# Another order of the SBUF regions: fp32r operands at one remainder to 512 bytes

### What does this kernel compute?

```python
def _swiglu(x, w_gate, w_up, w_down):
    return (jax.nn.silu(x @ w_gate) * (x @ w_up)) @ w_down
...
    z = x @ w_in                       # mixer: all projections of x at once
...
    merged = (gate[:, :, 0] * (y_mla @ w_br_mla)
              + gate[:, :, 1] * (y_mlstm @ w_br_mlstm)
              + gate[:, :, 2] * (y_ret @ w_br_ret))
    return merged @ w_out
...
    for l in range(DEPTH):
        x = _layer_norm(DN_ALPHA * x + 0.5 * _swiglu(x, ffn1_w_gate[l], ...), ln1_g[l], ln1_b[l])
        mix = _hybrid_mixer(x, positions, w_in[l], ...)
        x = _layer_norm(DN_ALPHA * x + mix, ln2_g[l], ln2_b[l])
        x = _layer_norm(DN_ALPHA * x + 0.5 * _swiglu(x, ffn2_w_gate[l], ...), ln3_g[l], ln3_b[l])
```

### Which lines change?

The order of the allocations changes; no tile changes its size and no instruction is added or removed. `r_rows`, `r_y`, `r_b`, `r_qk`, `r_rq` and `r_rk`, whose sizes are multiples of 512 bytes, now follow `xf` directly, so all of them have the remainder of the ring, `xpair` and `xf`. `r_u2` (22656 bytes, 128 over a multiple of 512) comes after them, then `r_mv`, then the small tiles. The unused tile `pause` goes away.

```diff
     xf = sb("xf", [P, KC, SEQ])
+
+
+    r_rows, r_y, r_b, r_qk, r_rq, r_rk = (region(n) for n in (5120, 24576, 15360, 8192, 4096, 4096))
+    r_u2, r_mv = region(22656), region(4096)
     stats = sb("stats", [P, TT, 2, 6])
...
     a_col = sb("a_col", [P, TT, HEADS])
-    pause, warm = sb("pause", [P, 1]), sb("warm", [P, 1])
-
-
-    r_u2, r_rows, r_y, r_b = region(22656), region(5120), region(24576), region(15360)
-    r_qk, r_mv, r_rq, r_rk = region(8192), region(4096), region(4096), region(4096)
+    warm = sb("warm", [P, 1])
     assert at[0] <= nc.sbuf_top, (at[0], nc.sbuf_top)
```

### Where does the old version spend its time?

How to read it: one execution, slowest core, us unless ns; L and a number is a source line. 1 busy time by engine, 2 the same in 40 slices (tenths; PEclk the granted TensorE clock), 3 DMA queues, 4 the chain that set the end, 5 groups by cost and what they waited for, 6 DMA issues and landing times.

```text
span 1338.4 us, 19320 instructions
## 1 busy us (share of the span) xinstructions
PE 1325.7 (99%) x8369; PEld 1190.4 (89%) x8369; DVE 931.4 (70%) x1010; ACT 654.5 (49%) x670; POOL 69.1 (5%) x59
## 2 busy tenths in 40 slices
PE   8999999999999999999999999999999999999998
PEld 8888889998999988888898888899889999988886
DVE  6566577999965666555675555879999656665555
ACT  5444447584543354444454444546746443544442
POOL 0397000000000000000000000000000000000000
PEclk9999999999999999999999999999999999999999
DMA  8755555533455555555555555546334555455552
GB/s 287 240 189 189 189 185 162 190 119 102 143 173 189 179 169 189 189 189 188 166 181 189 190 189 190 164 159 198 118 116 146 178 183 187 158 189 189 189 189 95
DMA packets 180340, 234.84 MB, mean 175 GB/s; under 512 B 7905, under 2 KB 154977, under 8 KB 180129
## 3 DMA queue, kind: packets, MB, share of 16 engines
q1 hardware_dynamic: 179872, 231.78, 52.8%
q0 software_dynamic: 240, 1.71, 0.4%
q10 hardware_dynamic: 144, 0.13, 0.1%
HBM read 232.56 MB, written 1.05 MB: 175 GB/s over the span
## 4 chain that ended last, share of the span: by engine, by line
PE 94%; DVE 3%; ACT 2%; issue 0%; DMA 0%; DVEq 0%
PE ps L1412 21%; PE ps L1401 21%; PE ps L1325 10%; PE ps L1327 10%; PE ps L1326 10%; PE ps L1400 9%; PE ps L1390 5%; PE ps L1404 1%; DVE wlo L804 1%; PE ps L1347 1%; PE ps L1359 1%; PE ps L1581 1%; ACT whi L506 1%; PE ps L1599 1%; PE ps L1619 1%; PE ps L1629 1%
## 5 line engine op out<-in xcount | busy, mean ns | idle before, releaser
L804 DVE TENSOR_TENSOR wlo<-raw,whi 128x2048 fp32r<-128x2048 f32 (+1 forms) x218 | 491.9, 2273 | 171.3 <-ACT whi L506 171.0
L506 ACT ACTIVATE whi<-raw 128x2048 fp32r<-128x2048 f32 (+1 forms) x218 | 413.0, 1896 | 250.0 <-DMA raw<-ffn_w_gate 108.2
L1401 PE MATMUL ps<-xpair,whi 128*128 128x512 f32 x1216 | 422.1, 396 | 0.0
L1400 PE MATMUL ps<-xpair,wlo 128*128 128x256 f32 x1064 | 296.7, 279 | 0.0
L1325 PE MATMUL ps<-xpair,whi 128*128 128x256 f32 (+1 forms) x928 | 265.8, 286 | 0.0
L1327 PE MATMUL ps<-xpair,wlo 128*128 128x256 f32 (+1 forms) x928 | 262.5, 283 | 0.0
L1326 PE MATMUL ps<-xpair,whi 128*128 128x256 f32 (+1 forms) x928 | 262.5, 283 | 0.0
L1401 PEld LDWEIGHTS ps<-xpair,whi 128*128 128x128 f32 x1216 | 220.3, 188 | 42.6
L1400 PEld LDWEIGHTS ps<-xpair,wlo 128*128 128x128 f32 x1064 | 200.6, 189 | 6.9
L1326 PEld LDWEIGHTS ps<-xpair,whi 128*128 128x128 f32 (+1 forms) x928 | 177.2, 191 | 1.3 <-issue 1.0
L1325 PEld LDWEIGHTS ps<-xpair,whi 128*128 128x128 f32 (+1 forms) x928 | 177.3, 191 | 1.2 <-DVE wlo L804 0.5
(11 more groups left out here) (231 smaller groups left out, 1657.0 us busy)
## 6 DMA issues: line engine op xcount, KB each, us to landing
raw<-w_in SPq DMA_DIRECT2D x60, 1024.0 KB, 5.1
raw<-ffn_w_down SPq DMA_DIRECT2D x44, 1024.0 KB, 4.8
raw<-ffn_w_gate SPq DMA_DIRECT2D x43, 1024.0 KB, 5.2
raw<-ffn_w_up SPq DMA_DIRECT2D x43, 1024.0 KB, 5.2
raw<-w_br SPq DMA_DIRECT2D x12, 1024.0 KB, 5.0
raw<-w_out SPq DMA_DIRECT2D x8, 1024.0 KB, 4.9
raw<-mla_w_uq SPq DMA_DIRECT2D x4, 576.0 KB, 3.9
raw<-mla_w_ukv SPq DMA_DIRECT2D x2, 1024.0 KB, 4.9
```

Source lines behind the costliest of these rows:

```text
L506: act.activation(whi[:, n % RING, 0:size_of(n)], raw[:, n % RING, 0:size_of(n)], ACT.Copy).then_inc(w_hi, 1)
L804: dve.tensor_tensor(w_low(n), raw[:, n % RING, 0:size_of(n)], whi[:, n % RING, 0:size_of(n)].bitcast(F32), ALU.subtract).then_inc(w_lo, 1)
L1400: pe.matmul(ps[:, bank, 0:SEQ], wl[:, kk, cols], xhi[:, kk, :], start=False, stop=False)
L1401: last = pe.matmul(ps[:, bank, :], wh[:, kk, cols], xpair[:, kk, :, :], start=kk == 0, stop=kk == KC - 1)
```

### How long did it take before?

| What | Value |
|---|---|
| Median of the runs | 1340.91 us |
| The profiled execution, its span | 1340.68 us, 1338.4 us |
| TensorE matmul, busy | 1325.7 us, 99% of the span |
| VectorE, ScalarE, busy | 931.4 us, 654.5 us |
| TensorE's share of the chain that ended last | 94% |
| Mean granted TensorE clock | 0.999 |
| Matmuls x by `whi`, 512 columns (L1401), by `wlo`, 256 columns (L1400) | 1216, 1064 |
| Matmuls of the mixer's projections (L1325 to L1327, 256 columns) | 3 x 912 |
| Matmuls with `hhi`/`hlo` and `hhi_last`/`hlo_last` (L1412, 512 columns) | 960, 96 |
| Matmuls with `yhi`/`ylo` (L1325 to L1327, 256 columns) | 576 |
| Matmuls with `mhi`/`mlo` (L1412, 512 columns) | 192 |

### Faster or slower?

The kernel needs nearly the same time, 0.15% less.

The median is 1339.12 us (22 runs) against 1341.13 us before: a ratio of 0.9985, 95% interval [0.9978, 0.9991]. The kernel became 2.0 us faster. The forecast was 1341.3 us, 0.4 us above the 1340.91 us that it started from.

What follows compares the result with a forecast made beforehand. The matrix engine was taken as the bound, busy 1325.7 of 1338.4 us. A 0.8 us gain against a loss of 1.2 to 1.5 us summed to about half a microsecond more: 1341.3 us, range 1338.0 to 1344.5.

Steps and rivals of the forecast that it cites:

- The down product: Feed-forward matmuls with hhi and hlo, 1,056 of 512 columns; one every 229 ns with hhi, predicted not to change.
- the value projection: Product of xpair and weights, already at equal remainders; its 231 ns suggested that equal remainders do not pay.
- The output product: Output projection with mhi, 192 matmuls at 233 ns; at 229 ns they would give back 0.8 us.
- The branch product: Products with yhi, 576 matmuls of 256 columns at 118 ns; at 120 to 120.5 they lose 1.2 to 1.5 us.
- The x products: Matmuls with xpair, most of the work; they read and write what they did, so no change was expected.
- The way to a slower kernel: The down product falls from 229 to mhi's 233 ns, 4.6 us; with the branch's 1.5, 1347 us; chance of slower 0.17.
- A faster kernel: Needs overhead to shrink in the x products too, through less collision with VectorE and ScalarE; chance of faster 0.13.

### Why was the prediction wrong, and where it was right?

**The main cause.** The down product's matmuls start every 227 ns instead of 229 once the hidden activations, their stationary operand, lie at the weights' remainder to 256 bytes. Over 1,056 matmuls this gives the 2.0 us (1.85 and 0.19 by the intervals of the trace) that the kernel gained. With these tiles alone put back 64 bytes below, the kernel took 1341.21 us, like the 1341.13 of before and unlike the 1339.12 of after.

**The step that failed.** The prediction said that equal remainders would not help the down product, since a product that already had them, the value projection, took 231 ns. That was a mis-sized term: no change in place of -2.0 us. The 231 came from one row that merges eight matmuls of the kernel before: (2.01 - 0.39) / 7. Seven of the eight intervals that begin in it were held at 228 to 236 ns. The next row of the same product in the same trace gives (1.98 - 0.39) / 7 = 227 ns:

```profile
204.97 1.98 PE L1390 MATMUL ps<-whi,xpair 128*128 128x512 f32 x8
```

Against 227 ns, 229 is worth 1,056 times 1.9 ns or 2.0 us. So the merged row showed a slow stretch and not the interval that equal remainders give. Its operands did not move: after the change the row reads 1.98 us, but with hhi alone 256 bytes above, where the down product keeps its 227 ns, it takes 2.00 us. VectorE wrote x and ScalarE weights during this row in the kernel before, but likewise in the kernel after, so these writes alone do not explain it; what held it there stays open.

**The output product.** The prediction gave back 0.8 us at 229 ns; it measured 1.16 us, as it too fell to 227. The direction was right, and the size fell short by the same 2 ns.

**The branch product.** The prediction let it lose 1.2 to 1.5 us, from 118 to 120 or 120.5 ns. It lost 1.22 us, and the small latent products, which it left out, 0.23. That matching remainders cost time here was seen rightly: with the operands of the branch, latent and output products put back to 64 above, the first two returned to 118 ns, and the kernel took 1338.81 us. Together the three products lost 0.29 us (1.22 and 0.23 less 1.16), close to the 0.4 us of the forecast, which had nothing for the down product.

**The x products.** They were to stay, and nearly did: -0.44 us of 856.69, and likewise in every experiment (856.0 to 856.4). What gives this was not tried; 0.17 us of it lie in the value projections, where the slow row was.

**The way to a slower kernel.** The prediction saw that the down product might come to mhi's 233 ns and the kernel to 1347 us. It did come to 233 ns when hhi alone was put 64 bytes above the ring, where mhi (the output product's operand) had been: 1345.67 us. But that is not where the change put it. A faster kernel was tied to a gain in the x products; the down product alone gave the 2.0 us.

**What an interval is made of.** With equal remainders and the activations stationary, 512 columns take 227 ns and 256 take 120, so a column costs 107 / 256 = 0.42 ns at a granted clock of 0.999 of 2.4 GHz, and a rest of 13 ns is left in each matmul; this is an estimate from two sizes. With hhi 64 or 128 bytes above the ring the rest grows to 19 ns, if a column costs the same there. The Trainium skill, "TensorEngine Tiling (Array Packing)", section "Instruction Overhead", states an overhead of some 60 cycles for each matmul. The 13 ns here are 31 cycles at 2.4 GHz, and the measurement decides.

**What stays open.** The runs show that the two operands' places count against each other, not by what means. Whether it is the read of the next stationary operand against the stream of the moving one, and why 64 below costs less than 64 above, no run tells apart.

### What carries over to other kernels?

Where TensorE bounds a kernel, look at the interval from start to start of each product, not at busy time or mean duration, and compare products by the place of their two operands: in this fp32r kernel a bad distance between the activations and the weights cost up to 6.3 ns on each 512-column matmul. Where the activations were stationary and the weights streamed with 512 columns, activations at the weights' remainder to 256 bytes were the best of the places tried; where the weights were stationary and the activations streamed with 256 columns, activations 64 bytes above were 2 ns better than equal; so try each product by itself. When an effect of 2 ns decides, take an interval from many rows of a product and not from one: here the next row of the same product, 227 ns instead of 231, would have given the gain.

### What did the runs show of the hardware that was not expected?

- The price differs by the side, at the same 64 bytes: the stationary hhi 64 bytes above the streaming weights costs 6.3 ns for a 512-column matmul, 64 below 1.9 ns, and 256 above nothing (227.0 ns).
- The absolute address showed no part in it: with every large operand moved by 64 bytes the kernel took 1338.79 us, with the same 227 and 120 ns.
- All places tried for hhi are multiples of 64 bytes and still differ by up to 6.3 ns a matmul. The Trainium skill, "SBUF — State Buffer", section "Operand start alignment", asks only for a multiple of the element size, 4 bytes for fp32, and says that this is about legality, not speed; the runs agree that a legal start can be a slow one.
